# Start of an eight-core decoder step: the first x tile, the constants and the first sum of squares rearranged

### What is the reference?

```python
# layer 0
x = x + 0.5 * swiglu_ffn(rmsnorm(x, g[0, 0]), w_in[0, 0], w_out[0, 0])
x = x + gla_mixer(rmsnorm(x, g[0, 1]), ...)        # gated linear attention
x = x + 0.5 * swiglu_ffn(rmsnorm(x, g[0, 2]), w_in[0, 1], w_out[0, 1])
k, v = shared_kv(x, kv_norm, kv_w, k_norm, pos)
# layer 1
x = x + 0.5 * swiglu_ffn(rmsnorm(x, g[1, 0]), w_in[1, 0], w_out[1, 0])
x = x + attention(rmsnorm(x, g[1, 1]), k, v) @ attn_w_out     # dilated windows
x = x + 0.5 * swiglu_ffn(rmsnorm(x, g[1, 2]), w_in[1, 1], w_out[1, 1])

def rmsnorm(x, g):          # over d_model = 1024
    return x * rsqrt(mean(x * x) + 1e-6) * g
def swiglu_ffn(x, w_in, w_out):     # 1024 -> 2 * 2688 -> 1024
    gate, up = split(x @ w_in); return (silu(gate) * up) @ w_out
```

### What does the change do?

The first x tile is loaded over SyncE's and ScalarE's queues in turn, with no constant before it. Weight unit 0 waits until x block 3 has landed and unit 1 until block 7 has. `CF` and the samples are asked for behind x, and `CB` and three small tables behind weight units 10 and 13. The ones are set on chip by VectorE. The first eight squares of `t0` are made by ScalarE (even blocks) and VectorE (odd blocks), and TensorE sums them in eight matmuls.

```diff
-    first = {(0, "fi0", 1): [("x", "b0", 5)]}
+    first = {(0, "fi0", 0): [("x", "b0", 3)], (0, "fi0", 1): [("x", "b0", 7)]}
...
@@ load_x
+            qe = SP
+            if T.t == 0:
+                qe = (SP, ACT)[q % 2]
+            if T.n == 32:
+                yield need(lambda: "CF" in S.lastw)
...
-            yield O(SP, (lambda e, q=q, w=w, src=src, ms=ms: e.dma_start(
+            yield O(qe, (lambda e, q=q, w=w, src=src, ms=ms: e.dma_start(
...
-        for m in range(8):
-            yield from square(T, m)
+        def squares(half):
+            for m in half:
+                yield from square(T, m)
+
+        if T.t:
+            yield from squares(range(8))
+        else:
+            for z in range(2):
+                TH.spawn(squares(range(z, 8, 2)), -1, T.rank)
@@ square
-        yield act(T.h[:, m, :], T.x[:, m, :], AF.Square, T.n, [xk(T, m)], [hk(T, m)], scale=1.0 / 32)
-        if T.n == 512:
+        if T.t == 0 and sqn == 0 and m % 2:
+            yield stt(T.h[:, m, :], T.x[:, m, :], 1.0 / 1024, T.x[:, m, :], ALU.mult, ALU.mult, T.n, [xk(T, m)], [hk(T, m)])
+        else:
+            yield act(T.h[:, m, :], T.x[:, m, :], AF.Square, T.n, [xk(T, m)], [hk(T, m)], scale=1.0 / 32)
+        if T.n == 512 and (T.t or sqn):
@@ norm_stats
+        if T.t == 0 and sqn == 0:
+            (b,) = yield from get_banks(1)
+            for m in range(8):
+                yield need(lambda: ("sq", T.nm, sqn, m) in done)
+                yield mm(PS[b], [(ones, T.h[:, m, :])], [hk(T, m), "ONE"], b, n, start=(m == 0), stop=(m == 7))
+        else:
...                                      # as before, with "ONE" in place of "CB"
@@ tile_thread
         yield from ffn(T, 0, False)
+        yield need(lambda: "loaded" in done)
         yield from norm(T, 8)
@@ start of the program
-    S.op(SP, lambda e: e.dma_start(out=CF[:], in_=cfd[:, :]), [], ["CF"], cost=0.1, dma="c0", nbytes=A_END * 512)
-    S.op(PL, lambda e: e.dma_start(out=CB[:], in_=cbd[:, :]), [], ["CB"], cost=1.0, dma="c1", nbytes=B_END * 512)
     TH.spawn(weights(0), -30)
     TH.spawn(weights(1), -29)
 
     def prologue():
+        def after(j):
+            u = units[(0, "fi0", j)]
+            return need(lambda: u.ready)
+        yield O(DVE, lambda e: e.memset(ones, 1.0), [], ["ONE"], 0.2)
+        yield need(lambda: S.lastw.get(("x", "b0", 7)) is not None)
+        yield O(SP, lambda e: e.dma_start(out=CF[:], in_=cfd[:, :]), [], ["CF"], cost=0.1, dma="c0", nbytes=A_END * 512)
...                                      # negb
+        yield after(6)
...                                      # memsets of U, Sbf, dec
+        yield after(10)
+        yield O(PL, lambda e: e.dma_start(out=CB[:, B_ID:], in_=cbd[:, B_ID:]), [], ["CB"], cost=1.0, dma="c1", nbytes=(B_END - B_ID) * 512)
+        yield after(13)
...                                      # WG2, WLR, stabs
+        done.add("loaded")
```

More of the change, by code:

```diff
@@ L684, in norm_stats @@
         sqn = T.sqn
[L685 to L688, removed]
+        if T.t == 0 and sqn == 0:
[4 more added lines that the diff above has]
+        else:
+            yield need(lambda: all(("sq", T.nm, sqn, m) in done for m in range(8)))
+            (b,) = yield from get_banks(1)
+            ms = [T.sum] if n == 512 else range(8)
+            yield mm(PS[b][:, 0:n], [(ones, T.h[:, m, :]) for m in ms], [hk(T, m) for m in ms] + ["ONE"], b, n)
         (i,) = yield from T.pool.get("rs", 1, 1)
@@ L909, in rmsq @@
             (b,) = yield from get_banks(1)
-            yield mm(PS[b], [(ones, s4[:, :, f, :]) for f in range(2)], [pool.key(q), "CB"], b, n)
+            yield mm(PS[b], [(ones, s4[:, :, f, :]) for f in range(2)], [pool.key(q), "ONE"], b, n)
             pool.put("sqo", q)
@@ L1141, in gla_s @@
             yield act(sq.rearrange("p (h n) -> p h n", h=4), oT[:, f::2, :], AF.Square, 128, [rk(T, "go")], pk_, scale=1.0 / 16)
-            yield mm(PS[b][:, 0:128], [(ones, sq)], pk_ + ["CB"], b, 128, start=(f == 0), stop=(f == 1))
+            yield mm(PS[b][:, 0:128], [(ones, sq)], pk_ + ["ONE"], b, 128, start=(f == 0), stop=(f == 1))
         yield act(RS.rearrange("p h n -> p (h n)"), PS[b][:, 0:128], AF.Ln, 128, [("ps", b)], pk_, bias=EPS)
@@ L1379, in fp @@
                 return ins
-            yield O(PE, fp, pk + ["CB"] + [kb[3][1] for kb in kbs], [("ps", b)], c_mm(nb * 4, 64) * 1.5 + c_mm(nb, 256))
+            yield O(PE, fp, pk + ["ONE"] + [kb[3][1] for kb in kbs], [("ps", b)], c_mm(nb * 4, 64) * 1.5 + c_mm(nb, 256))
             yield from evac(g, b, o, d, qsl, None)
@@ L1442, in fp @@
                 return ins
-            yield O(PE, fp, pk + ["CB"] + [("Vg2", z) for z in range(t + 1)], [("ps", b)], 0.48)
+            yield O(PE, fp, pk + ["ONE"] + [("Vg2", z) for z in range(t + 1)], [("ps", b)], 0.48)
             yield from evac(2, b, o, d, None, r4)
@@ L1542, in fp @@
                 return ins
-            yield O(PE, fp, [uv.key, "Vsn", "CB", rk(T, "P")], [("ps", b)], 1.4)
+            yield O(PE, fp, [uv.key, "Vsn", "ONE", rk(T, "P")], [("ps", b)], 1.4)
             uk.left -= 1
@@ L1584, in prologue @@
     def prologue():
+        def after(j):
[4 more added lines that the diff above has]
+        yield O(SP, lambda e: e.dma_start(out=CF[:], in_=cfd[:, :]), [], ["CF"], cost=0.1, dma="c0", nbytes=A_END * 512)
+        yield O(DVE, lambda e: e.tensor_scalar(out=negb, in0=G[:, 56:60], scalar1=-1.0, scalar2=None, op0=ALU.mult), ["CF"], ["negb"], 0.1)
+        yield after(6)
+        yield O(PL, lambda e: e.memset(U[:], 0.0), [], [("U", hd) for hd in range(4)], 2.0)
+        yield O(PL, lambda e: e.memset(Sbf[:], 0.0), [], [("Sbf", 0), ("Sbf", 1)], 1.0)
+        yield O(PL, lambda e: e.memset(decb[1][:], 1.0), [], [("dec", "b1", hd) for hd in range(4)], 0.2)
+        yield after(10)
+        yield O(PL, lambda e: e.dma_start(out=CB[:, B_ID:], in_=cbd[:, B_ID:]), [], ["CB"], cost=1.0, dma="c1", nbytes=(B_END - B_ID) * 512)
+        yield after(13)
         yield O(PL, lambda e: e.dma_start(out=WG2[:], in_=gg2[:, :]), [], ["WG2"], cost=1.0, dma="c2", nbytes=32768)
```

### Where does the old version spend its time?

How to read it: one execution, slowest core, us unless ns; L and a number is a source line. 1 busy time by engine, 2 the same in 40 slices (tenths; PEclk the granted TensorE clock), 3 DMA queues, 4 the chain that set the end, 5 groups by cost and what they waited for, 6 DMA issues and landing times.

```text
span 2366.8 us, 42650 instructions; the slowest of 8 cores (2353.9 to 2366.8 us)
## 1 busy us (share of the span) xinstructions
PE 2308.5 (98%) x14660; PEld 1130.0 (48%) x14660; DVE 1224.0 (52%) x2180; ACT 1171.9 (50%) x2316; POOL 316.9 (13%) x598
## 2 busy tenths in 40 slices
PE   5999999999999999999999899999999999999999
PEld 2445545554445444445444355454444444544444
DVE  4535674466434566456443355644664355644742
ACT  4634655554643465554552156555555335644541
POOL 1111111111111111110111111111111111011010
PEclk9999999999999999999999899999999999999999
DMA  9997798888997999977999988888899999598793
GB/s 171 176 167 129 143 156 136 130 138 146 160 154 126 179 158 159 174 131 144 183 157 173 172 133 141 138 141 144 154 157 172 162 155 177 94 158 146 138 173 90
DMA packets 101362, 357.11 MB, mean 151 GB/s; under 512 B 12528, under 2 KB 17440, under 8 KB 101024
## 3 DMA queue, kind: packets, MB, share of 16 engines
q0 software_dynamic: 84032, 326.13, 83.3%
q1 hardware_dynamic: 17120, 28.25, 3.9%
HBM read 662.94 MB, written 15.40 MB: 287 GB/s over the span
## 4 chain that ended last, share of the span: by engine, by line
PE 94%; DMA 4%; issue 1%; DVE 1%; ACT 0%; SPq 0%; ACTq 0%; DVEq 0%; POOLq 0%
PE pst L617 90%; DMA ring<-wfi 2%; DMA ring<-wfo 1%; DMA x<-xp 1%; PE pst L1412 1%; PE pst L1351 1%; DMA ring<-wqd 1%; PE pst L1373 0%; PE pst L989 0%; PE pst L972 0%; PE pst L990 0%; PE pst L1377 0%; PE pst L1435 0%; DVE h L633 0%; ACT pb L622 0%
## 5 line engine op out<-in xcount | busy, mean ns | idle before, releaser
L617 PE MATMUL pst<-h,ring 128*128 128x512 bf16 x6144 | 1382.8, 380 | 4.3 <-DVE h L633 3.1
L617 PEld LDWEIGHTS pst<-h,ring 128*128 128x128 bf16 x6144 | 589.9, 98 | 701.4 <-issue 27.6
L617 PE MATMUL pst<-r,ring 128*128 128x512 bf16 x3136 | 711.6, 382 | 8.6 <-DMA ring<-wfo 8.6
L622 ACT ACTIVATE pb<-pb 128x512 f32<-128x512 f32 x856 | 535.0, 629 | 66.4 <-DVE pb L825 7.8
L622 ACT ACTIVATE pb<-pst 128x512 f32<-128x512 f32 (+1 forms) x472 | 278.5, 595 | 447.2 <-PE pst L617 440.0
L630 DVE TENSOR_TENSOR pb<-pb,pst 128x512 f32<-128x512 f32 x368 | 252.0, 686 | 452.4 <-ACT pb L622 448.9
L617 PEld LDWEIGHTS pst<-r,ring 128*128 128x128 bf16 x3136 | 303.0, 98 | 368.6 <-issue 19.0
L513 POOL DMA_DIRECT2D ring<-wfi x336 | 177.4, 529 | 1101.3 <-PE pst L617 1000.3
L622 ACT ACTIVATE h<-x 128x512 bf16<-128x512 f32 x192 | 119.0, 627 | 364.3 <-DVE x L633 270.5
L630 DVE TENSOR_TENSOR r<-pb,pst 128x512 bf16<-128x512 f32 x336 | 230.5, 687 | 46.3 <-DVE pb L630 39.1
L633 DVE SCALAR_TENSOR_TENSOR x<-pst,x 128x512 f32<-128x512 f32 x128 | 88.3, 690 | 219.1 <-PE pst L617 218.7
(11 more groups left out here) (150 smaller groups left out, 1098.2 us busy)
## 6 DMA issues: line engine op xcount, KB each, us to landing
ring<-wfi POOLq DMA_DIRECT2D x336, 512.0 KB, 8.5
ring<-wfo POOLq DMA_DIRECT2D x128, 672.0 KB, 8.3
ring<-wgl POOLq DMA_DIRECT2D x64, 512.0 KB, 7.0
x<-xp SPq DMA_DIRECT2D x16, 512.0 KB, 11.5
y_p<-x SPq DMA_DIRECT2D x32, 256.0 KB, 8.0
ring<-wqd POOLq DMA_DIRECT2D x12, 512.0 KB, 12.5
ring<-wod POOLq DMA_DIRECT2D x16, 384.0 KB, 9.1
ring<-wkv POOLq DMA_DIRECT2D x8, 512.0 KB, 7.6
```

What stands on the lines that cost most here:

```text
L617: ins = e.matmul(out, lhsT=l, rhs=r, start=(start and i == 0), stop=(stop and i == last), skip_group_check=skip)
L622: return O(ACT, lambda e: e.activation(out=out, in_=in_, func=func, scale=scale, bias=bias), reads, writes, c_act(n))
```

### What were the times without the change?

| what | value |
|---|---|
| time, median of 3 runs | 2367.81 us (2367.75 to 2571.14) |
| profiled execution: span of the slowest core (core 5) | 2366.8 us |
| spans of the 8 cores | 2353.9 to 2366.8 us |
| TensorE busy | 2308.5 us (98%) |
| VectorE busy | 1224.0 us (52%) |
| ScalarE busy | 1171.9 us (50%) |
| GpSimd busy | 316.9 us (13%) |
| bytes written by DMA | 357.11 MB, mean 151 GB/s |
| read from HBM | 662.94 MB |
| mean granted TensorE clock, core 5 | 0.992 |

### Faster or slower?

The edit hardly moved the run time (-0.37%).

| | before | after |
|---|---|---|
| time, median of 6 runs of each | 2369.82 us | 2360.10 us |
| ratio of after to before, undisturbed runs | | 0.9963, 95% interval 0.9951 to 0.9975 |
| profiled execution: its time, span of the slowest core | -, 2366.8 us | 2357.01, 2355.2 us |
| mean span of the 8 cores, profiled execution | 2359.4 us | 2351.4 us |
| last quarter of the first x tile lands, median of the cores | 19.1 us | 11.8 us |

The kernel became faster by 0.37%, or 8.8 us of 2370 (2370 times 0.0037; by the interval 5.9 to 11.6 us). The highest times of both kernels, above 2500 us, are of executions in the chip's slow state, in which a die shows a lower granted clock (0.92 to 0.94 in the kernel after); the ratio leaves them out.

The account below looks back on a forecast made before the run. TensorE is busy for 98% of the span, so only idle time at the start can be won: x 6 us plus norm 3 us, 6 of 9 kept, 2367.8 - 6 = 2361.8; predicted 2361.5 us, range 2355 to 2368.

Parts of the forecast that it names:

- First step: Loading of the first x tile at the start: x lands near 12 us instead of 18.5, 6 us earlier.
- The working by bytes: At the start, CB, unit 0, CF and samples read about 2 MB beside x's 2 MB; afterwards about half a unit stays ahead.
- Second step: Norm of t0, from last squares to first h: 3.5 us instead of 6.4, a saving of 3 us.
- the 3 us of the sum: The norm's predicted saving, from 6.4 to 3.5 us, as counted into the 9 us at the first matmul.
- Third step: From t0's first matmul on: of 8 to 9 us, 6 are kept; the norm's saving mostly turns into waiting for units.
- 6 us and about 1: Weight units at the start: they move by x's 6 us, plus about 1 us as unit 0 fills a DMA gap.
- the waiting of the prediction: TensorE after its first matmuls: the norm's saving of 3 us mostly turns into waiting for weight units.
- The rival: Weight rings and later program: gated units come later, both rings start starved, new order opens later gaps, giving 2370 us.

### Why was the prediction right, and where it was wrong?

The prediction gave 2361.5 us, 6 us less than before, within 2355 to 2368. The kernel takes 2360.1 us; by the ratio of runs it became 8.8 us faster (interval 5.9 to 11.6). Direction and range were right, the size was low by a third, and the terms that it was added up from were off to both sides. Of the times below, those of landings and starts are of the median core in one profiled execution each; "h" is the normed x that the first matmuls read, block by block, and "t0" the first tile of 512 tokens.

**The cause of the gain.** The whole first x tile lands 7.3 us earlier (19.1 to 11.8 us), and squares on two engines with sums on TensorE keep the norm from giving that back: from x whole to the first h it takes 5.1 us, before 5.3. So the first h starts 7.5 us earlier (24.4 to 16.9 us), t0's first matmul 7.8 us, and TensorE's whole work moves with it: it is 8.0 us ahead once the work of 50 matmuls lies behind it and 9.0 after 4000. With the new order of the transfers alone TensorE was 5.4 us ahead and the time ratio to the kernel before 0.9974; with the squares and the sum alone 2.2 us and 0.9982; with both 8.0 us and 0.9963. With the constants CB and weight unit 0 asked for first again, 5.5 of the 8.0 us were lost, and 3.0 of these came back when the samples' squares were held back until t0's h: those two transfers delay x by 2.7 us, and still more the samples and the constants CF, which are asked for last and which the norm's instructions wait for.

**First step: x lands near 12 us instead of 18.5, 6 us earlier.** The landing was right (12.05 us on the slowest core), the gain too small. The 18.50 us is the third of x's four quarters; on that core the last one landed at 19.7. Without that slip the same estimate gives 7.7 us there, and 7.3 were measured on the median core. The working by bytes is borne out only in part: with CB and unit 0, about 1.9 of the 2 MB that it counts, put back, x was whole at 14.5 us, 2.7 of the 7.3 us later. What brings the other 4.6 us is not shown: CF and the samples ahead of x, or the three small tables that were asked for beside it.

**Second step: the norm takes 3.5 us instead of 6.4, a saving of 3 us.** The 3.5 us was right for a kernel in which nothing stands between: with squares and sum alone, it took 3.5 us from x whole to h, on all 8 cores. The saving was not 3 us: the same stretch was 5.3 us before (the 6.4 was counted from squares of the third quarter), so 1.8, and h came 2.0 us earlier. In the change itself next to nothing of it shows, 5.1 against 5.3 us, because the samples now land late and their squares and their h stand between on ScalarE and VectorE; with these held back it was 4.0 us. What the new norm is worth beside the early x shows only against a kernel without it: with the early x and the old chain of adds the stretch grew to 7.9 us and h came 2.6 us later (19.5 against 16.9). Every add takes 0.87 us and there are seven; an x that lands faster no longer hides them. The old stretch was a measure of the old landing, not of the chain alone. That the 3 us of the sum are near these 2.6 is luck.

**Third step: of the 8 to 9 us at the first matmul only 6 are kept, as the norm's saving mostly turns into waiting for units.** This is the step that failed. The first matmul came 7.8 us earlier (25.6 to 17.8) and 8.0 us of progress were kept. The landings moved much as the prediction had it, 6 us and about 1: units 1 to 5 came 5.6 to 5.9 us earlier and units 6 to 8 6.5 to 7.0 (mean of the cores). For unit 6, a refill, that is 44.3 to 37.8 us, though it was asked for over 7 us earlier, since TensorE had let go of its place by then. But the waiting did not grow: from t0's first matmul to the work of 200, TensorE waited for weight units for 1.4 us before and 1.3 us after. The units gained less time than the matmuls, and the difference came out of their lead: t0 first used units 1 to 5 on average 8.1 us after their landing in the kernel before, and 5.8 us in the kernel after. The chain in the trace before showed one long transfer in front of a long run of matmuls (TensorE sat idle for 1.6 us before it), and that was read as a bound on all that stands behind it.

An h that is earlier still was not kept, which looks like the waiting of the prediction but is mainly something else: with the samples held back t0's first matmul started another 1.2 us earlier, of which 0.2 us were left after 50 matmuls, with no wait for a weight unit between; TensorE went at the pace at which VectorE makes h (8 blocks in 5.4 us), and the samples' matmuls, which had filled those gaps, came behind. Only after that did the waits for units grow, from 1.2 to 1.8 us (ratio 0.9969). In the kernel before, too, h was not everywhere the last thing that the first matmul waited for: on four of the 8 cores, the slowest among them, a samples' matmul ahead of it waited for unit 1, on core 5 until 26.52 us with h begun at 24.96:

```profile
26.52 0.59 PE L617 MATMUL pst<-hsb,ring 128*128 128x32 bf16 x16 [3.08 <-DMA ring<-wfi]
```

**The rival, that starved rings and a new order would open gaps later and give 2370 us,** did not come. On the slowest core of each kernel TensorE's waits behind 60 us are nearly the same: 10.3 and 10.1 us for the output weights, 3.6 and 4.0 us for the input weights.

**What stays open.** The ratios of the change (0.9963), of the change with x on one queue and of the change with the samples held back (both 0.9969) have intervals of about 0.001 to either side. Whether the second queue is worth half a microsecond or nothing can't be told from them. How much is owed to waiting with CB and how much to waiting with unit 0 was not separated, nor what CF and the samples ahead of x and the small tables beside it each cost.

### What carries over to other kernels?

Where the busiest engine is at 98%, look at what it waits for before its first real work, and bring in first everything that this work needs: the large tile, and the small constants and side inputs too, which with more bulk transfers under way landed 5.8 us later (CF: 16.2 us from issue to landing instead of 10.4). Before counting from a landing, make sure that it is the last part of the tile. When a load gets faster, look again at the chain behind it: work that it hid comes into the open, and a half of a change that saves 2.0 us alone can be worth 2.6 beside the other. To see whether time won at the start is kept, follow how much work has been done by when, not how busy the engine was.

### What did the runs show that was not expected?

- Busy time misleads where matmuls come singly. TensorE's busy time in the first 60 us was 40.7 us both with the transfers alone and with the squares alone, and yet the first was 3.1 us further in its work after 50 matmuls (33.2 against 36.3). Eight sums over squares count 3.7 us (1.87 us for four), sixteen matmuls in a row 3.61 us. The Trainium skill ("Trainium Kernel Development and Optimization", section "Performance Expectations") calls matmul busy time a bad metric, since matmuls are pipelined; there it speaks of the distance to the roofline, and this case's rows show the same for progress.
- What is asked for last suffers most from bulk transfers beside it. The samples' 128 KB took 4.2 us to land in the kernel before, where they stood ahead of x on SyncE's queue, 11.9 us behind x, and 16.7 us behind x with CB and unit 0 on GpSimd's queue beside them (slowest cores). By the same CB and unit 0 the first two quarters of x did not get later (7.2 and 6.6 us from issue to landing, then 6.9 and 6.7), and the last two by 2.4 and 3.1 us (10.1 and 10.6, then 12.5 and 13.7). Whether the small size matters beside the place in the order was not tested.
